# Adaptive modulation with the weights as left operand, x loaded first, and U's first k slices begun on seven banks between the modulation blocks

## Chip, cores and metric
The kernel runs on the 8 cores of one Trainium2 chip. Every core runs the same program on its own inputs. The metric is the device time in microseconds of the slowest core. The engines of a core are named as in the profile: PE (TensorE matmuls), PEld (its weight loads), DVE (VectorE), ACT (ScalarE), POOL (GpSimd) and SP (SyncE, which here only issues DMAs).

## What is computed
One block with adaLN modulation, a gated DeltaNet branch and an S5 branch. What matters here is its beginning: the modulation, the normalised and modulated input h, and the projection u_s5 of h, which feeds the S5 scan.

```python
mod = c @ w_ada[layer] + b_ada[layer]
shift, scale, gate = jnp.split(mod, 3, axis=-1)
h = rmsnorm(x) * (1.0 + scale[:, None, :]) + shift[:, None, :]
proj = h @ w_in[layer]
qkv, z_a, beta_in, a_in, u_s5, z_b, gate_a, gate_b = jnp.split(proj, split_idx, axis=-1)
...
y_b = s5_branch(u_s5, z_b, ...)
```

x is 1024 x 1024 in float32, c has 1024 values, w_ada is 1024 x 3072, and u_s5 has 512 columns. The S5 parameters (steps, angles, powers, tables) are computed from small inputs s5p, s5b, s5c and s5d.

## The kernel before
x comes in 8 tiles of 128 rows (n), D = 1024 is cut into 8 slices of 128 (k). The program is written engine by engine, with semaphores between them; each engine goes through its list in the order in which it is written. There is no planner: the written order is the order on each engine.

**Normalising and transposing x.** For each tile ACT squares and sums (L491), DVE turns the sum into a mean (L793), POOL raises it to -0.5 (L572), DVE scales the tile (`normalise`, L795), PE transposes it in 8 pieces (`transpose_x`, L627), and ACT copies the result into xT (`evict_x`, L484). xr holds 3 tiles; the loads of tiles 3 to 7 are issued by ACT as tiles become free.

**Modulation.** Four blocks f are needed here, shift and scale for each half of D (`ADA`). A block of w_ada is 1024 x 512, loaded in two pieces of 1 MB (u = 2f, 2f + 1) into the two places of wada. c, spread over 128 columns (cB), is the left operand, a piece's 4 slices of 128 x 512 the right one (`modulation`, L638): every row of the bank then holds the same 512 values. DVE brings them into columns: it multiplies by the identity, sums, adds the bias (`column_block`, L801 to L807), and adds one to the scale (`one_plus_scale`, L815).

**h and its two parts.** For each half of D, ACT multiplies xT by the scale (L507), DVE adds the shift (`shifted`, L878), ACT rounds to hH (L510), and DVE, or POOL for slices 4 and 6, writes hL = h - hH (`h_lo`, L343). The weights are split the same way: ACT writes wH (`split_hi`, L160), POOL wL (`split_lo`, L165). A product is then three matmuls (`product3`, L170 to L172).

**U.** For each slice k and each of 8 banks jr (every eighth position of the sequence, shifted by jr), one product3 is summed into bank jr: 8 x 8 x 3 = 192 matmuls of 512 columns. Banks 4 and 5 also serve the modulation, so U starts after the last block has been read (`ada_out`). At the end ACT copies the even banks (L524) and DVE the odd ones (L925) into un; PE transposes un in 32 pieces (L669); ACT (L527) and DVE (L928) copy the result into ug; then PE begins the S5 work (`weights`, L679), which needs all of ug and the first weights made by DVE (`first_weights`, L895 to L898).

**DVE's list** in this part: normalise 0 to 2; S5 angle and factor (L247 to L283); normalise 3; rotations (L289 to L292); normalise 4; column_block 0; normalise 5; powers (L301 to L311); normalise 6; the first table's start and its doubling by 2 (L834 to L850); column_block 1; normalise 7; doubling by 4; the first half of h; column_block 2; doubling by 8; column_block 3; the second half of h; the second table; two of the four sets of output powers; the first weights; three skip terms (L905); its copies of U and of the transposed U.

**POOL's list**: the 8 powers of -0.5, nine instructions on the S5 parameters (`s5_params_pool`, L224 to L232), split_lo 0 and 1, h_lo of slices 4 and 6, split_lo 2 and 3, two sets of output powers (L424 to L428), then the further weights (L603 to L607).

**SP's queue**: x 0 and 1, the constants, x 2, the four S5 inputs, pieces 0 to 3 of w_ada (each waiting for its place), the mask, pieces 4 to 7, tiles 0 to 2 of w, small inputs, tile 3 of w.

Of the kernel before, what the change touches and what calls it, by code (L numbers as in the profile page):

```python
# [73 lines left out]
RX, RA = 3, 2  # L74
# [20 lines left out]
def build_program(nc, a, out, g_dram):  # L95
    ctx = ExitStack()
    with ctx:
# [96 lines left out]
        def s5_step_size(act):  # L194
            act.wait_ge(s5_in, 64)
            act.activation(Q(DTT), s5p[:, 2, :], ACT.Exp).then_inc(par_act, 1)
# [14 lines left out]
        def s5_params_pool(pool, bscr):  # L211
            pool.wait_ge(par, PAR_FACTOR)
            pool.wait_ge(s5_in, 64)
# [4 lines left out]
            n = [0]  # L218
# [5 lines left out]
            link(pool.tensor_tensor(bbst[:, :, :], fi, bi, ALU.mult))  # L224
            link(pool.tensor_tensor(r_, fr, br, ALU.mult))
            link(pool.tensor_tensor(r_, r_, bbst[:, :, :], ALU.subtract))
            link(pool.tensor_tensor(i_, fr, bi, ALU.mult))
            link(pool.tensor_tensor(bbst[:, :, :], fi, br, ALU.mult))
            link(pool.tensor_tensor(s5b[:, 1, :, :], i_, bbst[:, :, :], ALU.add))
            link(pool.tensor_copy(s5b[:, 0, :, :], r_))  # L230
            link(pool.tensor_copy(bbst[0:PS, :, :], s5b[0:PS, 0, :, :]))
            link(pool.tensor_copy(bbst[PS:P, :, :], s5b[PS:P, 1, :, :]))  # L232
# [9 lines left out]
        def s5_angle(dve, link, n):  # L242
# [3 lines left out]
            dve.wait_ge(s5_in, 64)  # L246
# [69 lines left out]
        with ExitStack() as c1:  # L316
            s1 = sb_in(c1)
            xr = nc.alloc_sbuf_tensor_at("xr", [P, RX, D], F32, offset=h_at + KT // 2 * T * 4)
            tables = s1("tables", [P, 3 * D])
            xT = s1("xT", [P, KT, T])  # L320
            wada = s1("wada", [P, RA, KT // 2, CW])
# [10 lines left out]
            cB_done, ada_used, ada_out = sem("cB_done"), sem("ada_used"), sem("ada_out")  # L332
# [16 lines left out]
            cB = early[:, 7 * P:15 * P].rearrange("p (k t) -> p k t", k=KT)  # L349
            pick = early[:, 28 * P:32 * P].rearrange("p (q d) -> p q d", q=4)  # L350
# [79 lines left out]
            with nc.Block() as block:  # L430
                @block.sync
                def _(sp):
                    def load_ada(f):

                        m, half = ADA[f]
                        for r in range(2):
                            u = 2 * f + r
                            if u >= RA:
                                sp.wait_ge(ada_used, u - RA + 1)
                            sp.dma_start(wada[:, u % RA, :, :], a["wada"][2 * m + half][:, r * KT // 2:(r + 1) * KT // 2, :]).then_inc(ada_in[u % RA], 16)  # L440
# [1769 lines left out]
```

## Time and profile before
| what | value |
|---|---|
| runs shown | 714.1, 715.91, 715.93 us, median 715.91 |
| profiled execution | 712.58 us |
| its span on the slowest core (4) | 710.5 us |
| spans of the cores | 699.5 to 710.5 us |
| PE busy | 632.6 us (89% of the span) |
| DVE busy | 479.6 us (68%) |
| ACT busy | 262.4 us (37%) |
| POOL busy | 167.3 us (24%) |

The span runs from the first to the last instruction of a core; the profiled execution's own time is 2.1 us longer. A busy share is a mean over stages with different limits; which wait matters in a stage is read from the engines' order of time. The profile gives the granted clock of TensorE as a share of its full rate of 2.4 GHz: 0.50 is the 1.2 GHz level.

### The profile page before, as it was taken

The page shows a single profiled execution, that of the slowest core. Times are in us where ns is not written, and L with a number is a line of the kernel's source. Part 1 is how long each engine was busy: PE and PEld are TensorE (multiplying, and loading weights), DVE is VectorE, ACT ScalarE, POOL GpSimd, SP SyncE. Part 2 cuts the span into 40 slices and gives each one's busy share as a digit, 9 for nine tenths or more (in the row PEclk, how much of TensorE's full clock was granted, in tenths as well). Part 3 has the DMA queues.
Part 4 walks back from the last instruction along what each step waited for, and adds up shares of the span by engine and source line. Part 5 has one row for each costly group of instructions (what it writes and reads, how often), then busy time and mean ns, then how long its engine had stood idle before and what let it go on. Part 6 is the DMA issues. An engine that isn't in the chain of part 4 may idle for free. (4 is left out here: it accounts for less than half of the span.)

```text
span 710.5 us, 9913 instructions; the slowest of 8 cores (699.5 to 710.5 us)
## 1 busy us (share of the span) xinstructions
PE 632.6 (89%) x3482; PEld 476.5 (67%) x3482; DVE 479.6 (68%) x1303; ACT 262.4 (37%) x644; POOL 167.3 (24%) x130
## 2 busy tenths in 40 slices
PE   2849699599898899999999999999999999999974
PEld 2433599586485377877877887878778877575531
DVE  2689899847302225688888878888888788875132
ACT  3535410132031244644355345453563444322110
POOL 1023394473000113402213124032221211101000
PEclk9977688678886899999999999999999999999998
DMA  8846100013205383501203105021030030447573
GB/s 270 260 154 199 43 1 0 1 18 51 89 3 177 104 231 129 147 32 56 93 2 99 51 1 129 21 79 71 1 90 1 7 112 3 154 166 228 197 204 122
DMA packets 22787, 67.41 MB, mean 95 GB/s; under 512 B 7361, under 2 KB 7697, under 8 KB 21714
## 3 DMA queue, kind: packets, MB, share of 16 engines
q1 hardware_dynamic: 21216, 63.05, 29.2%
q10 hardware_dynamic: 1522, 3.72, 1.7%
q8 instruction: 28, 0.46, 0.3%
q14 instruction: 21, 0.17, 0.1%
HBM read 65.03 MB, written 0.56 MB: 92 GB/s over the span
## 5 line engine op out<-in xcount | busy, mean ns | idle before, releaser
L170 PE MATMUL ps<-hH,wH 128*128 128x512 f32 (+1 forms) x320 | 132.0, 412 | 1.6 <-PEq L1015 1.4
L172 PE MATMUL ps<-hH,wL 128*128 128x512 f32 (+1 forms) x320 | 118.5, 370 | 0.0
L171 PE MATMUL ps<-hL,wH 128*128 128x512 f32 (+1 forms) x320 | 118.1, 369 | 0.0
L165 POOL TENSOR_TENSOR wL<-raw,wH 128x1024 fp32r<-128x1024 f32 x27 | 65.5, 2429 | 176.3 <-ACT wH L160 176.3
L170 PEld LDWEIGHTS ps<-hH,wH 128*128 128x128 f32 x320 | 60.8, 190 | 10.9 <-issue 4.9
L172 PEld LDWEIGHTS ps<-hH,wL 128*128 128x128 f32 x320 | 60.3, 189 | 10.8
L1580 ACT ACTIVATE xs<-ps,cols 128x128 f32<-128x128 f32 x56 | 20.6, 367 | 118.1 <-PE ps L1433 118.0
L171 PEld LDWEIGHTS ps<-hL,wH 128*128 128x128 f32 x320 | 60.9, 190 | 4.3
L1758 DVE SCALAR_TENSOR_TENSOR kc<-cin_k,cw,kc 128x1024 f32<-128x1024 f32 x24 | 30.8, 1282 | 13.0 <-ACT kc L1513 12.4
L1706 POOL TENSOR_TENSOR dec<-dec,cst 128x128 f32<-128x128 f32 x8 | 3.6, 455 | 141.4 <-ACT dec L1558 141.4
L638 PE MATMUL ps<-wada,p 128*128 128x512 f32 x64 | 34.1, 691 | 2.2 <-DMA wada<-in_wada_dram 2.1
L1394 PE MATMUL ps<-R,X 64*64 64x64 f32 (+1 forms) x384 | 33.4, 238 | 2.3 <-ACT R L1587 2.3
L1394 PEld LDWEIGHTS ps<-R,X 64*64 64x64 f32 (+1 forms) x384 | 31.1, 154 | 5.3 <-ACT R L1587 3.9
L170 PE MATMUL ps<-wH,hH 128*128 128x512 f32 x64 | 28.6, 448 | 6.5 <-DVE p L801 6.5
L627 PE MATMUL ps<-cst,xr 128*128 128x128 f32 x64 | 12.7, 368 | 23.9 <-DVE xr L795 23.9
L160 ACT ACTIVATE wH<-raw 128x1024 fp32r<-128x1024 f32 x28 | 29.6, 1060 | 9.7 <-DMA eye<-in_eye_dram 5.6
L1241 PE MATMUL ps<-raw,hO 128*128 128x512 f32 x60 | 31.0, 607 | 0.2
L1758 DVE SCALAR_TENSOR_TENSOR vc<-cin_v,cw,vc 128x1024 f32<-128x1024 f32 x24 | 30.7, 1278 | 0.3
L1827 DVE TENSOR_TENSOR ps<-ps,R 128x8 f32<-128x8 f32 (+14 forms) x120 | 28.0, 233 | 4.1
L1829 DVE TENSOR_TENSOR R<-R,ps 128x8 f32<-128x8 f32 (+14 forms) x120 | 26.6, 222 | 4.1
L1433 PEld LDWEIGHTS ps<-rb,Y 128*128 128x128 f32 x112 | 19.2, 188 | 14.8 <-DVE rb L1881 6.8
L1881 DVE SCALAR_TENSOR_TENSOR rb<-ps,csc,vb 128x128 f32<-128x128 f32 x56 | 19.5, 349 | 14.2 <-PE ps L1415 14.0
(410 smaller groups left out, 1399.0 us busy)
## 6 DMA issues: line engine op xcount, KB each, us to landing
raw<-in_w_dram SPq DMA_DIRECT2D x63, 512.0 KB, 4.6
wada<-in_wada_dram SPq DMA_DIRECT2D x8, 1024.0 KB, 6.6
rg<-g_scratch SPq DMA_DIRECT2D x8, 512.0 KB, 7.2
gtan<-in_wgate_dram SPq DMA_DIRECT2D x8, 512.0 KB, 4.2
xr<-in_x_dram ACTq DMA_DIRECT2D x5, 512.0 KB, 8.5
kc<-in_w_dram SPq DMA_DIRECT2D x4, 512.0 KB, 8.5
xr<-in_x_dram SPq DMA_DIRECT2D x3, 512.0 KB, 6.7
Y<-in_w_dram SPq DMA_DIRECT2D x2, 512.0 KB, 9.5
```

Source lines behind the costliest of these rows:

```text
L160: act.activation(w_parts(t)[0], raw_of(t), ACT.Copy).then_inc(w_hi, 1)
L165: ins = eng.tensor_tensor(lo, raw_of(t), hi.bitcast(F32), ALU.subtract)
L170: pe.matmul(dst, lh, rh, start=first, stop=False)
L171: pe.matmul(dst, lh, rl, start=False, stop=False)
L172: return pe.matmul(dst, ll, rh, start=False, stop=last)
L638: mm = pe.matmul(ps[:, 4 + f % 2, :], cB[:, r * KT // 2 + k, :], wada[:, u % RA, k, :], start=(r == 0 and k == 0), stop=(r == 1 and k == K ...
L1241: mm = pe.matmul(acc_bank(name), hO[:, k, :], raw_of(t)[:, u % 2 * CW:(u % 2 + 1) * CW], start=(k == 0), stop=(k == KT - 1))
L1394: mm = pe.matmul(lev_y(g)[0:r, n, :], X[0:r, GT * g + n, 0:r], R[0:r, GT * g + n, :], start=True, stop=True)
L1580: act.activation(xs[:, :], AP, ACT.Copy, scale=col(h, C_ES, n)).then_inc(S["xs_done"], 1)
L1758: dve.scalar_tensor_tensor(acc[:, :], src[:, o + tap:o + tap + w], cw[:, h, SOFF[s] + tap:SOFF[s] + tap + 1], acc[:, :], ALU.mult, ALU.add ...
L1827: tt(row16(w), row16(w), N16[:, :, i:w].to_broadcast([P, NT, w]), ALU.mult).then_inc(S["sub_done"], 1)
L1829: tt(X16[:, :, 0:w], X16[:, :, 0:w], row16(w), ALU.add).then_inc(S["sub_done"], 1)
```

## The change
Modulation: a piece of w_ada is the left operand, in 16 squares of 128 x 128, and one column of c the right one, so that the bank receives the modulation as columns (`mod_at`): blocks 0 and 1 in four columns of banks 4 and 5, blocks 2 and 3 in columns of bank 7. DVE takes a block out with one instruction that adds bias and, for the scale, one. cB, pick and `one_plus_scale` are gone. x: xr holds all 8 tiles, in the place of hH; SP loads all of x, before w_ada. w_ada has six places: two in hL's lower half, wada's two (used twice) and two in hL's upper half. s5b now follows tile 0 of w, and s5c and s5d follow tile 2.

PE transposes all of x, does blocks 0 and 1, then slices 0 to 3 of U on banks 0 to 6, with block 2 after slice 1 and block 3 after slice 2; then, when the modulation has been read, slices 0 to 3 on bank 7, then slices 4 to 7 on all banks. ACT copies all eight banks of U, the first seven as each is finished. DVE normalises all tiles first; the S5 parameters follow; `column_block` 2 and 3 wait for all eight pieces. The doubling by 8 moves behind the second half of h. POOL's parameter work is cut in three, behind split_lo 0 and split_lo 1.

Places and sizes:

```diff
-RX, RA = 3, 2
+RX, RA = 4, 4
...
+            xr = nc.alloc_sbuf_tensor_at("xr", [P, NT, D], F32, offset=h_at)
+            ada_low, ada_high = (nc.alloc_sbuf_tensor_at(n, [P, 2, KT // 2, CW], F32, offset=h_at + (KT + k) * T * 4) for n, k in (("ada_low", 0), ("ada_high", KT // 2)))
...
+            ada_piece = [t[:, n, :, :] for t in (ada_low, wada, ada_high, wada) for n in range(2)]
...
+            mod_at = lambda f: ps[:, 4 + f, 0:4] if f < 2 else ps[:, 7, 4 * f:4 * f + 4]
```

SP's queue:

```diff
+                        if u >= RA:
+                            sp.wait_ge(ada_in[u % RA], 16)
+                        if u >= 6:
+                            sp.wait_ge(ada_used, u - 3)
+                        sp.dma_start(ada_piece[u], a["wada"][2 * m + half][:, r * KT // 2:(r + 1) * KT // 2, :]).then_inc(ada_in[u % RA], 16)
                     for n in range(2):
+                        load_x(n)
                     sp.dma_start(cst[:, :, :], a["cst"]).then_inc(k_in, 16)
+                    load_x(2)
+                    sp.dma_start(s5p[:, :, :], a["s5p"]).then_inc(small_in, 16)
+                    for n in range(3, NT):
+                        load_x(n)
+                    for u in range(4):
+                        load_ada(u)
                     sp.dma_start(mask[:, :], a["mask"]).then_inc(mask_in, 16)
+                    load_w(sp, 0)
+                    sp.dma_start(s5b[:, :, :, :], a["s5b"]).then_inc(s5_in, 16)
+                    for u in range(4, 6):
+                        load_ada(u)
+                    load_w(sp, 1)
+                    for u in range(6, 8):
+                        load_ada(u)
+                    load_w(sp, 2)
```

ACT:

```diff
+                        if n == 3:
+                            s5_step_size(act, small_in)
                     evict_x(NT - 1)
+                    s5_sines(act)
+                    s5_magnitudes(act)
...
+                        act.wait_ge(mod_done, 2 * (half + 1))
...
                     act.wait_ge(xT_done, NT)
+                    split_hi(act, 0)
                     scaled_and_split(0)
-                    split_hi(act, 0)
                     split_hi(act, 1)
                     scaled_and_split(1)
...
-                    for jr in range(0, STEP, 2):
+                    for jr in range(STEP):
+                        if jr < STEP - 1:
+                            act.wait_ge(u_full, jr + 1)
```

POOL:

```diff
-                    s5_params_pool(pool, bscr)
                     split_lo(pool, 0)
+                    pool.wait_ge(par, PAR_FACTOR)
+                    pool.wait_ge(s5_in, 16)
+                    s5_params_pool(pool, bscr, 0)
                     split_lo(pool, 1)
-                    for k in HL_POOL:
-                        h_lo(pool, k)
+                    s5_params_pool(pool, bscr, 1)
+                    s5_params_pool(pool, bscr, 2)
+                    h_lo(pool, HL_POOL[0])
                     split_lo(pool, 2)
+                    h_lo(pool, HL_POOL[1])
```

PE:

```diff
-                            for k in range(KT // 2):
-                                mm = pe.matmul(ps[:, 4 + f % 2, :], cB[:, r * KT // 2 + k, :], wada[:, u % RA, k, :], start=(r == 0 and k == 0),
-                                               stop=(r == 1 and k == KT // 2 - 1))
+                            for j in range(KT // 2):
+                                for k in range(KT // 2):
+                                    mm = pe.matmul(mod_at(f)[:, j:j + 1], ada_piece[u][:, k, j * P:(j + 1) * P],
+                                                   cT[:, r * KT // 2 + k:r * KT // 2 + k + 1], start=(r == 0 and j == 0 and k == 0),
+                                                   stop=(r == 1 and j == KT // 2 - 1 and k == KT // 2 - 1))
...
+                    for n in range(NT):
                         transpose_x(n)
+                    pe.wait_ge(small_in, 48)
+                    modulation(0)
+                    modulation(1)
+
+                    for k in range(KT // 2):
+                        wait_h(k)
+                        for jr in range(STEP - 1):
+                            u_part(k, jr)
+                        if k in (1, 2):
+                            modulation(k + 1)
+                    pe.wait_ge(mod_done, len(ADA))
+                    for k in range(KT // 2):
+                        mm = u_part(k, STEP - 1)
...
+                    for k in range(KT // 2, KT):
+                        wait_h(k)
+                        for jr in range(STEP):
+                            mm = u_part(k, jr)
+                            if k == KT - 1:
+                                mm.then_inc(u_full if jr < STEP - 1 else w_used, 1)
```

DVE:

```diff
-                        dve.wait_ge(ada_used, 2 * f + 2)
-                        dve.tensor_tensor(pick[:, :, :], ps[:, 4 + f % 2, :].rearrange("p (q d) -> p q d", q=4),
-                                          cst[:, IDENT:IDENT + 1, :].to_broadcast([P, 4, P]), ALU.mult).then_inc(ada_out, 1)
...
+                        dve.wait_ge(ada_used, 2 * f + 2 if f < 2 else 2 * len(ADA))
...
+                        dve.scalar_tensor_tensor(modT[:, c0:c0 + 4], mod_at(f), 1.0 if m == SCALE else 0.0, bada[:, c0:c0 + 4],
+                                                 ALU.add, ALU.add).then_inc(mod_done, 1)
...
+                    dve.wait_ge(small_in, 48)
...
-                    for n in range(3):
+                    dve.wait_ge(k_in, 16)
+                    for n in range(NT):
                         normalise(n)
-                    s5_angle(dve, link, n_par)
+                    s5_angle(dve, link, n_par, small_in)
                     s5_factor(dve, link, n_par, are, aim)
...
                     table_double(ct, st_, 2)
+                    column_block(0)
                     column_block(1)
...
                     h_lo(dve, KT // 2 - 1)
+                    table_double(ct, st_, 4)
                     column_block(2)
-                    table_double(ct, st_, 8)
                     column_block(3)
...
+                    table_double(ct, st_, 8)
                     table_start(ct2, st2)
...
-                    dve.wait_ge(w_used, TILE_ZB)
-                    for jr in range(1, STEP, 2):
-                        dve.tensor_copy(un[:, :, jr, :], ps[:, jr, :].rearrange("p (g i) -> p g i", i=GI)).then_inc(un_done, 1)
```

How the order moves, at three places. First PE, from its first instruction to the first product of U. Before (L627 are the transposes of x, L638 the modulation, L170 to L172 a product of U):

```order
L627 MATMUL ps<-cst,xr 128x128 x24
L638 MATMUL ps<-wada,p 128x512 x8
L627 MATMUL ps<-cst,xr 128x128 x16
L638 MATMUL ps<-wada,p 128x512 x8
L627 MATMUL ps<-cst,xr 128x128 x24
L638 MATMUL ps<-wada,p 128x512 x16
L170 MATMUL ps<-wH,hH 128x512
L171 MATMUL ps<-wL,hH 128x512
L172 MATMUL ps<-wH,hL 128x512
```

And now (L647 are the transposes, L657 the modulation; ada_low and wada are pieces of w_ada):

```order
L647 MATMUL ps<-cst,xr 128x128 x64
L657 MATMUL ps<-cT,ada_low 128x1 x32
L657 MATMUL ps<-cT,wada 128x1 x32
L170 MATMUL ps<-wH,hH 128x512
L171 MATMUL ps<-wL,hH 128x512
L172 MATMUL ps<-wH,hL 128x512
```

The transposes are no longer interrupted, and two of the four blocks are gone from this place, as products of one column. Second, PE at the end of slice 1 of U, now:

```order
L170 MATMUL ps<-wH,hH 128x512
L171 MATMUL ps<-wL,hH 128x512
L172 MATMUL ps<-wH,hL 128x512
L657 MATMUL ps<-cT,ada_high 128x1 x32
L170 MATMUL ps<-wH,hH 128x512
L171 MATMUL ps<-wL,hH 128x512
L172 MATMUL ps<-wH,hL 128x512
```

Block 2 stands between slices 1 and 2; block 3 stands in the same way behind slice 2. Third, DVE between the halves of h. Before (L343 is `h_lo`, L801 to L815 the extraction of a block, L845 to L850 and L827 to L830 the doubling by 8 and its rotation, L878 `shifted`):

```order
L850 TENSOR_TENSOR tables<-tables 128x32x8
L827 TENSOR_TENSOR q<-q 128x32
L828 TENSOR_TENSOR q<-q 128x32
L829 SCALAR_TENSOR_TENSOR q<-q 128x32
L830 TENSOR_TENSOR q<-q 128x32
L801 TENSOR_TENSOR p<-ps,cst 128x512
L805 TENSOR_REDUCE modT<-p 128x4
L807 TENSOR_TENSOR modT<-modT,bada 128x4
L815 TENSOR_SCALAR modT<-modT 128x4
L878 SCALAR_TENSOR_TENSOR xT<-mask,modT,xT 128x1024 x3
```

And now (L347 is `h_lo`, L833 the extraction, L865 to L870 a doubling, L847 to L850 its rotation, L891 `shifted`):

```order
L870 TENSOR_TENSOR tables<-tables 128x32x4
L847 TENSOR_TENSOR q<-q 128x32
L848 TENSOR_TENSOR q<-q 128x32
L849 SCALAR_TENSOR_TENSOR q<-q 128x32
L850 TENSOR_TENSOR q<-q 128x32
L833 SCALAR_TENSOR_TENSOR modT<-ps,bada 128x4 x2
L891 SCALAR_TENSOR_TENSOR xT<-mask,modT,xT 128x1024 x3
L347 TENSOR_TENSOR hL<-xT,hH 128x1024
L891 SCALAR_TENSOR_TENSOR xT<-mask,modT,xT 128x1024
L347 TENSOR_TENSOR hL<-xT,hH 128x1024
L865 TENSOR_TENSOR tables<-tables,q 128x256
```

Ahead of the last two column blocks there is now the doubling by 4 (128x32x4) instead of that by 8; the doubling by 8 (128x256) stands behind the second half of h, in front of the second table.

## Rows read from the trace of the kernel before

**Rows 1.** Spans and mean granted clock of the cores.

```profile
core 0: 699.5 us, clock 0.965
...
core 4: 710.5 us, clock 0.926
```

**Rows 2.** Order of time, PE, core 4: start us, us, what, [idle before <- releaser].

```profile
78.87 0.79 PE L170 MATMUL ps<-wH,hH 128*128 128x512 f32 x1 [6.53 <-DVE p L801]
...
84.06 0.43 PE L170 MATMUL ps<-wH,hH 128*128 128x512 f32 x1
...
131.06 0.43 PE L172 MATMUL ps<-wH,hL 128*128 128x512 f32 x1
...
139.31 6.73 PE L669 MATMUL ps<-cst,xT 128*128 128x128 f32 x32 [7.81 <-DVE xT L925]
...
146.92 1.25 PE L679 MATMUL ps<-cst,wada 128*128 128x128 f32 x8 [0.88 <-DVE xT L928]
```

**Rows 3.** Order of time, DVE, core 4.

```profile
59.82 2.48 DVE L878 SCALAR_TENSOR_TENSOR xT<-mask,modT,xT 128x1024 f32<-128x1024 f32 x2
...
75.34 0.43 DVE L847 TENSOR_TENSOR tables<-tables 128x256 f32<-128x256 f32 x1
...
78.08 0.69 DVE L801 TENSOR_TENSOR p<-ps,cst 128x512 f32<-128x512 f32 x1
...
79.72 0.17 DVE L815 TENSOR_SCALAR modT<-modT 128x4 f32<-128x4 f32 x1
...
136.78 2.47 DVE L925 COPY xT<-ps 128x512 f32<-128x512 f32 x4
```

**Rows 4.** The page's group of L638; order of time of PE and PEld, core 4.

```profile
L638 PE MATMUL ps<-wada,p 128*128 128x512 f32 x64 | 34.1, 691 | 2.2 <-DMA wada<-in_wada_dram 2.1
...
16.50 1.97 PE L627 MATMUL ps<-cst,xr 128*128 128x128 f32 x8 [2.42 <-DVE xr L795]
...
30.87 1.09 PE L627 MATMUL ps<-cst,xr 128*128 128x128 f32 x8 [2.29 <-DVE xr L795]
...
16.50 1.57 PEld L627 LDWEIGHTS ps<-cst,xr 128*128 128x128 f32 x8 [2.82 <-DVE xr L795]
```

**Rows 5.** Order of time, PEld, core 4, at the end of a head.

```profile
354.09 0.30 PEld L1422 LDWEIGHTS ps<-cst,qsq 128*128 128x128 f32 x2
354.31 0.30 PEld L1423 LDWEIGHTS ps<-qc,kc 128*128 128x128 f32 x2
```

**Rows 6.** Order of time, ACT, core 4: the square of x tile 2.

```profile
13.72 1.02 ACT L491 ACTIVATE ps<-xr 128x1024 f32<-128x1024 f32 x1
```

**Rows 7.** Stretches of DVE, core 4: from:to, length, DVE busy (instructions), PEclk, DMA share, GB/s.

```profile
16.36:18.75 2.39, 2.04 (x12) 1.00 1.01 353
20.77:25.03 4.26, 3.56 (x19) 1.00 0.68 213
26.55:29.22 2.67, 2.29 (x13) 1.00 0.95 235
33.72:41.20 7.48, 6.62 (x27) 1.00 0.86 300
42.71:47.30 4.59, 3.81 (x21) 0.53 0.42 173
```

**Rows 8.** Order of time, DVE and POOL, core 4.

```profile
52.50 1.31 DVE L846 TENSOR_TENSOR tables<-tables,q 128x128 f32<-128x128 f32 x1
...
70.12 4.90 POOL L165 TENSOR_TENSOR wL<-raw,wH 128x1024 fp32r<-128x1024 f32 x2 [10.83 <-ACT wH L160]
```

**Rows 9.** Stretches, cores 4 and 0: PE, PEld, DVE, ACT, POOL busy, PEclk, DMA share, GB/s.

```profile
144.00:145.00 1.00, 1.00 (x7) 1.00 (x6) 0.28 (x1) 0.47 (x1) 0.00 (x0) 0.50 0.00 0
...
146.00:147.00 1.00, 0.12 (x2) 0.11 (x2) 0.69 (x1) 0.15 (x1) 0.90 (x1) 0.81 0.00 0
...
140.00:240.00 100.00, 91.21 (x501) 63.57 (x501) 35.88 (x56) 25.16 (x45) 19.80 (x10) 0.78 0.29 79
...
140.00:240.00 100.00, 87.81 (x527) 60.55 (x528) 40.88 (x62) 27.16 (x46) 23.62 (x13) 0.94 0.29 84
```

More of the change, by code:

```diff
@@ L217, in s5_params_pool @@
             r_, i_ = bscr[:, 0, :, :], bscr[:, 1, :, :]
-            n = [0]
+            n = [3 * part]
             def link(ins):
@@ L223, in link @@
                 pool.wait_ge(bb_done, n[0])
[L224 to L232, printed above, removed]
+            if part == 0:
+                link(pool.tensor_tensor(bbst[:, :, :], fi, bi, ALU.mult))
+                link(pool.tensor_tensor(r_, fr, br, ALU.mult))
+                link(pool.tensor_tensor(r_, r_, bbst[:, :, :], ALU.subtract))
+            elif part == 1:
+                link(pool.tensor_tensor(i_, fr, bi, ALU.mult))
+                link(pool.tensor_tensor(bbst[:, :, :], fi, br, ALU.mult))
+                link(pool.tensor_tensor(s5b[:, 1, :, :], i_, bbst[:, :, :], ALU.add))
+            else:
+                link(pool.tensor_copy(s5b[:, 0, :, :], r_))
+                link(pool.tensor_copy(bbst[0:PS, :, :], s5b[0:PS, 0, :, :]))
+                link(pool.tensor_copy(bbst[PS:P, :, :], s5b[PS:P, 1, :, :]))
         def s5_links(dve, n):
@@ L432, in _, with load_x @@
                 def _(sp):
[L433 to L440, printed above, removed]
+                    def load_x(n):
+                        if n >= RX:
+                            sp.wait_ge(x_in[n % RX], 16)
+                        sp.dma_start(xr[:, n, :], a["x"][n]).then_inc(x_in[n % RX], 16)
@@ L443, in _ @@
                     sp.dma_start(cst[:, :, :], a["cst"]).then_inc(k_in, 16)
-                    sp.dma_start(xr[:, 2, :], a["x"][2]).then_inc(x_in[2], 16)
-                    for dst, n in ((s5p, "s5p"), (s5b, "s5b"), (s5c, "s5c"), (s5d, "s5d")):
-                        ap = dst[tuple([slice(None)] * len(a[n].shape))]
-                        sp.dma_start(ap, a[n]).then_inc(s5_in, 16)
-                    for f in range(2):
-                        load_ada(f)
-                    sp.dma_start(mask[:, :], a["mask"]).then_inc(mask_in, 16)
@@ L451, in _ @@
-                    for f in range(2, 4):
-                        load_ada(f)
-                    for t in range(RW):
-                        load_w(sp, t)
+                    load_x(2)
[4 more added lines that the diff above has]
+                        load_ada(u)
+                    sp.dma_start(mask[:, :], a["mask"]).then_inc(mask_in, 16)
```

97 lines of the change are left out of this document (32 added, 65 removed).

## Prediction

> **What bounds the kernel now.** I read the spans of the cores first: core 4 ends last, at 710.5 us, core 0 at 699.5 [rows 1]. The page says that PE is 89% busy, so I looked for the early stretch in which it is not. PE's order of time shows it: the first product of U starts at 78.87, after a wait for DVE; the last starts at 131.06; PE then waits 7.81 us for DVE until 139.31; the transposes of U follow, and the S5 work proper (L679) starts at 146.92 [rows 2]. Behind it PE has no such gap until 171, so I count a shift of 146.92 as a shift of the end. What holds 146.92 is DVE's own list: it finishes the last modulation column at 79.89, does the second half of h, its S5 tables and powers, and only at 136.78 begins its four copies of U, which end at 139.25 [rows 3]; four copies of the transposed U come after. So U's products, done 8 us earlier, have slack, and the list of DVE has none. A step that lets PE begin U sooner is worth something only if DVE begins that list sooner too.
>
> **The change, part by part.** I follow core 4, and call M the moment at which modulation(3) ends on PE: column_block(2) and (3) now both wait for all eight pieces, and in DVE's order everything from the second half of h on stands behind them. Before, DVE was past that point at 79.89.
>
> *Blocks as left operand.* Four blocks took 34.1 us, 8.5 each; its 32 products in the source are 64 instructions in the trace, so an f32 product counts as two [rows 4]. A block is now 32 products of one column: 64 loads of 128x128, one column each. Such a product stands in the trace once per head (L1422): its two loads start at 354.09, the next line's at 354.31, so 0.11 us a load at the full clock [rows 5]. That is 64 x 0.11 = 7.0 us a block, and 8.7 at 0.81 of that clock. At the 1.2 GHz level eight loads of the transposes took 1.57 us and their eight matmuls 1.97 [rows 4], 0.20 to 0.25 each; with 0.22 a block is 14.1. So the block saves little or loses. I take 10, nearer to 8.7: it begins at the clock that U has, and as each load is followed by a single column, I expect the clock to fall on the way; no row shows a long stream of this kind. The Trainium skill (TensorE: Matmul & The Clock Gate, LDWEIGHTS (loading the stationary operand)) gives a load as its columns divided by 1.2, 107 ns for 128, without regard to the clock; as an estimate by that page a block would be 6.8 us, M 6.4 earlier than below and the result 731. The loads at the 1.2 GHz level, 0.20 us, speak against it.
>
> *The extraction on DVE.* Multiply by the identity, reduce, add and add one (78.08 to 79.89 for the last block, 1.8 us [rows 3]) become one instruction on 4 columns; I count 0.4 us for the two blocks that now stand behind M.
>
> *x first.* All eight tiles now come before the blocks. But the S5 parameters, which filled DVE's waits between tiles, stand behind normalise(7). Pace: ACT's square of tile 2 starts at 13.72, its transposes end at 18.47, an eviction takes 1.0, and two tiles are in turn: 5.75/2 = 2.9 us a tile, or 2.4 where the transposes take 1.09 [rows 4, 6]. I take 2.7. normalise(0) now also waits for s5p, issued behind x2, so I let the first tile slip by 1 us: tile 2's square at 14.5, tile 7's at 28.0, normalise(7) done 2.7 later at 30.7.
>
> *The chain of small DVE instructions.* Angle 2.4 us, factor 4.3, rotations 2.7, powers 7.5, table start and doubling by 2 4.6; between angle and factor 2.0 of waiting for ACT's sines (18.75 to 20.77), and 0.5 more as ACT must evict tile 7 first [rows 7]. Sum 24.0: DVE reaches column_block(0) at 54.7. POOL's first split and first three parameter products now fall into this stretch, since that split stands behind ACT's magnitudes, which I place near 40. While POOL ran such products, a DVE instruction on 128x128 took 1.31 us, three times what one on 128x256 takes elsewhere (0.43); two splits took POOL 4.90 [rows 3, 8]. They take turns, so 2.45 + 3 x 1.3 = 6.4 us of POOL cost DVE between 0 and 6.4; I take 4.5. Column blocks 0.4: 59.6. (Blocks 0 and 1 on PE end between 46 and 61, beside this.)
>
> *U starts.* One scaling on ACT (1.0, as its other instructions of this size [rows 6]), two shifts (2.48) and a subtraction of the same size (1.2) on DVE [rows 3], 0.2 between: 64.5. That is 14.4 us before 78.87, and by itself worth nothing, as said above.
>
> *From there to M.* Slice 0 on seven banks is 21 matmuls: the first 12 take 5.2 us (78.87 to 84.06), the other 180 of U 0.263 each (47.0/179 from 84.06 to 131.06) [rows 2]: 7.6. Slice 1: 5.5. Block: 10. Slice 2: 6, a little of it at the low clock. Block: 10. M = 64.5 + 39.1 = 103.6. DVE has done its first half and the doubling by 4 by about 79 and then sits idle for some 24 us.
>
> *From M on.* Before, 146.92 - 79.89 = 67.0. Two column blocks: +0.4. The doubling by 8 comes behind M instead of before it: 6 x 0.43 + 4 x 0.22 = 3.5 undisturbed [rows 3, 7]. All eight copies of U go to ACT, bank by bank, so its transposes are over while DVE is still at its tables: from the end of the skip terms (136.78) to L679 it took 10.1, now 4 x 0.7 + 0.1 = 2.9, so -7.2. POOL's splits, subtractions and powers stand after M as before, and so does what they cost DVE. 67.0 + 0.4 + 3.5 - 7.2 = 63.7: L679 starts at 167.3. PE has been idle since its transposes (U ends near M + 41, and 7 us more), so it restarts at 1.2 GHz instead of 0.81: four us of work, +1.5. Together 168.8 - 146.92 = +21.9 us.
>
> **Sum.** The profiled execution took 712.6 us; 712.6 + 21.9 = 734.5. The runs shown have a median of 715.9, 3.3 more, so I give 738. The new order of DMAs adds nothing here: piece 6 needs only the first half of block 1 consumed, some 40 us before block 3 wants it, and tile 0 of w and s5b come right behind four pieces, before ACT's split. Were they late, the splits' cost would fall later, not vanish.
> Ends: low, POOL costs nothing (-4.5), blocks at 8.7 (-2.6), slice 2 at 5.5 (-0.5), tiles at 2.4 (-1.6), no slow restart (-1.5): 727; I go to 723, since the list behind M may meet POOL less. High, blocks at 14.1 (+8.2), slice 2 at 7.6 (+1.6): 748.
>
> **Rivals.**
> 1. *The clock holds through the blocks and POOL is mostly out of the way.* M between 93 and 99: +11 to +17, about 730. For it: the transposes alone, half of whose time is loads, ended with the granted clock up from 0.50 to 0.81 [rows 9]. Against: they move 128 columns per load, the blocks one.
> 2. *The blocks run at 1.2 GHz throughout, and so does the start of the slice after each.* M = 64.5 + 7.6 + 5.5 + 14.1 + 7.6 + 14.1 = 113.4: 9.8 more than the forecast, 748.
> 3. *Not slower: cores 2 to 5 keep the full clock.* From 140 to 240 core 4 was granted 0.78 and core 0 0.94 [rows 9]; this and U is most of the 11 us between their spans [rows 1]. If PE's thinner start kept all cores at full clock until 240, each would be like core 0, with M = 64.5 + 7 + 4.5 + 7 + 4.5 + 7 = 94.5 and L679 at 94.5 + 63.7 + 1.5 = 159.7, 12.8 late: 699.5 + 12.8 = 712.3, today's span within 0.3%, 717.7 by the median. It decides only if the drop never comes; a drop that returns within U gives back less than half. Against: 192 dense matmuls of U remain on every core.
>
> **Chances.** My forecast (+18 to +27) 0.50, rival 1 0.30, rival 2 0.12, rival 3 0.08. About 0.3% (2 us) is what a measurement of this kernel can tell from no change. Rival 3 lies around zero: 0.04 within 0.3%, 0.04 faster; all else, 0.92, is slower. The range 723 to 748 leaves out rival 3 and half of rival 2.
>
> **What would show it.** Right: a gap of 15 to 30 us on DVE ahead of the third modulation column, ended by PE; that column after 95; DVE's skip terms ending after 155, with ACT's eight copies of U over 10 us or more before; L679 10 to 25 us later than 146.92; U starting between 58 and 68. The loads of the new blocks 0.11 to 0.14 us apart speak for rival 1, 0.2 for rival 2. Wrong: that column before 85, or L679 waiting for U's last product, or the full clock on all cores through U.

## The result, and the profile after

The changed kernel took 732.48 us (median of 4, 728.72 to 734.1) beside 715.92 for the kernel before (714.1 to 717.81): a recorded ratio of 1.0258, with a 95% interval of 1.0188 to 1.0328. By the medians that is 16.6 us slower (their quotient is 1.0231, inside the interval); the prediction said 738, some 22 us slower. Set beside the kernel before a second time (after_again, below), it took 733.2, nearly the same, but the kernel before only 705.6, with every core granted 0.956 or more over the run in eight of its nine executions: a ratio of 1.0386 (1.0360 to 1.0412). Executions in the slower state, in which a die or the whole chip took visibly longer, are left out of these times, counts and ratios, here and below. What a comparison makes of the change depends on the clock that the kernel before is granted in it.

Spans and mean granted clocks of three cores of the profiled execution, which answer to [rows 1]:

```profile
core 0: 730.5 us, clock 0.918
...
core 4: 722.3 us, clock 0.923
...
core 7: 732.3 us, clock 0.918
```

Core 4, slowest before, is 11.8 us later; core 0 is 31.0 later. The cores are now much alike. PE of core 4 in order of time (start, busy us, instruction, idle time ahead of it and what ended it):

```profile
13.64 3.65 PE L647 MATMUL ps<-cst,xr 128*128 128x128 f32 x16 [13.64 <-DVE xr L826]
...
34.49 13.65 PE L657 MATMUL ps<-cT,ada_low 128*128 128x1 f32 x64
48.00 13.79 PE L657 MATMUL ps<-cT,wada 128*128 128x1 f32 x64
67.07 0.79 PE L170 MATMUL ps<-wH,hH 128*128 128x512 f32 x1 [5.28 <-DVE hL L347]
...
79.63 11.10 PE L657 MATMUL ps<-cT,ada_high 128*128 128x1 f32 x64
98.14 9.31 PE L657 MATMUL ps<-cT,wada 128*128 128x1 f32 x64
...
148.47 3.71 PE L700 MATMUL ps<-cst,xT 128*128 128x128 f32 x32 [0.69 <-ACT xT L539]
...
171.52 1.94 PE L710 MATMUL ps<-cst,wada 128*128 128x128 f32 x8 [19.33 <-DVE xT L939]
```

U starts 11.8 us earlier than in [rows 2] and its transposes (L700) start 9.2 later; then PE waits 19.33 us for DVE, and the first weight transposes (L710, once L679) start at 171.52 instead of 146.92. DVE of the same core shows why:

```profile
11.87 0.15 DVE L824 TENSOR_SCALAR ss<-ss 128x1 f32<-128x1 f32 x1 [11.87 <-DMA s5p<-in_s5p_dram]
...
31.92 0.75 DVE L826 TENSOR_SCALAR xr<-xr,rstd 128x1024 f32<-128x1024 f32 x1 [0.66 <-POOL rstd L587]
...
42.84 2.28 DVE L290 TENSOR_TENSOR q<-q 128x32 f32<-128x32 f32 x1
...
61.83 0.16 DVE L833 SCALAR_TENSOR_TENSOR modT<-ps,bada 128x4 f32<-128x4 f32 x1 [0.31 <-PE ps L657]
...
107.56 0.23 DVE L833 SCALAR_TENSOR_TENSOR modT<-ps,bada 128x4 f32<-128x4 f32 x2 [26.18 <-PE ps L657]
...
119.61 2.57 DVE L865 TENSOR_TENSOR tables<-tables,q 128x256 f32<-128x256 f32 x1
...
166.48 2.50 DVE L917 TENSOR_TENSOR q<-cst,s5d 16x128 f32<-16x128 f32 x3
168.91 2.46 DVE L939 COPY xT<-ps 128x512 f32<-128x512 f32 x4
```

It waits 26.18 us for the last modulation block, until 107.56; before, it was past that point at 79.89. Work that is ready stands behind that wait (the tables and powers, which e1 below runs ahead of it), and from there to the end of its list DVE has no gap but those for ACT within h. The granted clock, in stretches of core 4 and then of core 0 (from:to, length, busy PE, PEld, DVE, ACT, POOL, granted clock, DMA share, GB/s):

```profile
140.00:240.00 100.00, 73.82 (x505) 57.10 (x505) 62.00 (x96) 26.62 (x47) 31.73 (x19) 0.89 0.16 37
...
140.00:240.00 100.00, 73.80 (x512) 58.47 (x512) 62.46 (x97) 25.96 (x46) 33.42 (x20) 0.89 0.13 31
```

Before, core 4 had 0.78 here and core 0 had 0.94 [rows 9]; now the eight cores lie between 0.86 and 0.90. These 100 us don't hold the same work in the two kernels, since PE now idles until 171.52. From the first weight transposes to the first product of L1060 (now L1071) it does: 470 or 471 instructions of PE. Core 4 before and now, then core 0 before and now:

```profile
146.92:239.10 92.18, 84.29 (x470) 57.27 (x470) 33.12 (x52) 21.87 (x40) 18.98 (x10) 0.79 0.31 85
...
171.52:254.70 83.18, 74.12 (x471) 51.30 (x471) 34.87 (x52) 21.95 (x40) 19.33 (x10) 0.94 0.35 94
...
148.30:229.50 81.20, 72.84 (x471) 50.27 (x471) 33.94 (x52) 21.93 (x40) 18.98 (x10) 0.96 0.33 97
...
173.79:257.50 83.71, 74.73 (x471) 51.72 (x471) 34.79 (x52) 21.91 (x40) 19.33 (x10) 0.93 0.34 94
```

Core 4 gets 9.0 us back here at a granted clock of 0.94 instead of 0.79; core 0, which had its clock before, gets nothing back.

### The profile page after: what moved, and what is told of

It reads as the page before. It is cut to its first block and busy times, and to the rows that moved or that the text cites. A ratio compares the mean times of both kernels' runs of the same rounds, so it can differ in the third digit from the quotient of the medians.

```text
span 732.3 us, 10285 instructions; the slowest of 8 cores (722.3 to 732.3 us)
## 1 busy us (share of the span) xinstructions
PE 640.7 (87%) x3674; PEld 504.0 (69%) x3674; DVE 473.5 (65%) x1288; ACT 264.8 (36%) x648; POOL 166.0 (23%) x130
## 5 line engine op out<-in xcount | busy, mean ns | idle before, releaser
L170 PE MATMUL ps<-hH,wH 128*128 128x512 f32 (+1 forms) x320 | 132.0, 413 | 1.6 <-PEq L1026 1.4
L172 PE MATMUL ps<-hH,wL 128*128 128x512 f32 (+1 forms) x320 | 118.5, 370 | 0.0
L170 PEld LDWEIGHTS ps<-hH,wH 128*128 128x128 f32 x320 | 60.8, 190 | 10.9 <-issue 4.9
L172 PEld LDWEIGHTS ps<-hH,wL 128*128 128x128 f32 x320 | 60.3, 189 | 10.8
L170 PE MATMUL ps<-wH,hH 128*128 128x512 f32 x64 | 30.4, 474 | 10.3 <-DVE hL L347 5.3
L647 PE MATMUL ps<-cst,xr 128*128 128x128 f32 x64 | 14.5, 406 | 23.5 <-DVE xr L826 23.5
L1769 DVE SCALAR_TENSOR_TENSOR vc<-cin_v,cw,vc 128x1024 f32<-128x1024 f32 x24 | 30.7, 1278 | 0.3
L647 PEld LDWEIGHTS ps<-cst,xr 128*128 128x128 f32 x64 | 11.9, 212 | 25.7 <-issue 17.0
L170 PEld LDWEIGHTS ps<-wH,hH 128*128 128x128 f32 x64 | 21.1, 330 | 12.0 <-POOL wL L165 5.4
L171 PE MATMUL ps<-wL,hH 128*128 128x512 f32 x64 | 29.4, 459 | 0.0
```

The source lines that it names most:

```text
L170: pe.matmul(dst, lh, rh, start=first, stop=False)
L171: pe.matmul(dst, lh, rl, start=False, stop=False)
L172: return pe.matmul(dst, ll, rh, start=False, stop=last)
L647: tr = pe.transpose(ps[:, 2 * (n % 2) + k // 4, k % 4 * P:(k % 4 + 1) * P], xr[:, n, k * P:(k + 1) * P], ident)
L1769: dve.scalar_tensor_tensor(acc[:, :], src[:, o + tap:o + tap + w], cw[:, h, SOFF[s] + tap:SOFF[s] + tap + 1], acc[:, :], ALU.mult, ALU.add ...
```

## The experiments

Beside each other stand kernels of one comparison, which share the runs of the kernel before. There were three: in the first the kernel before took 716.9 us, in the second 706.8, in the third 705.6 (medians). Ratios are to it, as recorded; they are not exactly the quotients of the medians given here.

**Where does the time go: DVE's list, or PE's row?** Theory A is the prediction's: everything behind the last modulation block on DVE is late by as much as that block. Two edits shorten that path from opposite ends. The first moves work of DVE out from behind the block (e1; the lines leave their old place further down):

```diff
                     table_double(ct, st_, 4)
+                    table_double(ct, st_, 8)
+                    table_start(ct2, st2)
+                    table_double(ct2, st2, 2)
+                    table_double(ct2, st2, 4)
+                    dve.wait_ge(par_act, PAR_ACT)
...
                     column_block(2)
                     column_block(3)
```

> DVE's doubling by 8, second table and four power tables (measured 122.83 to 155.49 behind the last block in the changed kernel, some 15 us where POOL doesn't interfere) stand ahead of column_block(2), in DVE's wait of 26 us. Theory A (what counts is how long DVE's list is behind the last modulation block): that wait falls from 26 to about 10 us, the list behind it is 15 to 30 us shorter, and the first weight transposes start not when DVE is through but when ACT's copies of U are (155.8): 156 to 160 instead of 174.9, so 715 to 718 us instead of 732.5. Rival B (PE's own row is the bound: blocks and U's products): the first weight transposes stay past 170 and the time within 4 us of 732.5. Rival C (POOL only moves its interference to what now stands there): the output powers and first weights take twice their 9 and 5.4 us, first weight transposes at 163 to 168, 722 to 727 us.

> The tables in DVE's wait once more, beside the changed kernel itself: by the first weight transposes of its first profile (151.9 to 155.8 instead of 169.3 to 174.8) 15 to 19 us less than the changed kernel, ratio to it 0.974 to 0.980, and within 1% of the kernel before.

The first comparison left one execution, 720.0 us (715 to 718 forecast), and no ratio, so it was run again beside the changed kernel: 718.0 against 733.2, 15.2 less, 1.0182 of the kernel before (1.0159 to 1.0205). The lower end of A's forecast against the changed kernel holds (0.979); "within 1% of the kernel before" does not, since there that kernel took 705.6. In the first profile DVE's wait on core 4 is 12.28 us, ended by the same block at 108.49, and the first weight transposes start at 151.9 to 156.2 on the eight cores. B is out. C's mechanism is there, its price was not decisive: POOL now slows the first of the output powers (3.50 us at 120.56, 1.36 in the changed kernel).

```profile
108.49 0.23 DVE L833 SCALAR_TENSOR_TENSOR modT<-ps,bada 128x4 f32<-128x4 f32 x2 [12.28 <-PE ps L657]
...
120.56 3.50 DVE L426 TENSOR_TENSOR p<-s5c,ca 128x1152 f32<-128x1152 f32 x1
...
155.79 1.94 PE L710 MATMUL ps<-cst,wada 128*128 128x128 f32 x8 [2.34 <-DVE xT L939]
```

The second moves the block forward and delays U by it (e2):

```diff
-                    modulation(0)
-                    modulation(1)
+                    for f in range(len(ADA)):
+                        modulation(f)
...
-                        if k in (1, 2):
-                            modulation(k + 1)
```

> Blocks 2 and 3 stand right behind 0 and 1, none within U. Theory A: all four run at the 1.2 GHz level, 13.7 us each, so the last ends at 65.2 + 27.4 = 92.6 instead of 110.65; the first weight transposes start 64.1 behind it, at 156.7 instead of 174.9: 714 to 716 us. U starts at 93 instead of 70.4 and that costs nothing of its own. Rival B (PE's row is the bound): U starts 22 us later, its blocks cost 7.6 us more than amid U, and the end is 5 to 22 us later: 737 or more. A wait on DVE of about 8 us ahead of column_block(2) instead of 26 goes with A.

It took 715.4 us, 0.9981 of the kernel before (0.9954 to 1.0008). DVE's wait is 7.92 us and ends at 91.67; the first weight transposes start at 153.9 to 156.7 (156.7 forecast). Core 4:

```profile
91.67 0.23 DVE L831 SCALAR_TENSOR_TENSOR modT<-ps,bada 128x4 f32<-128x4 f32 x2 [7.92 <-PE ps L657]
...
156.73 1.94 PE L708 MATMUL ps<-cst,wada 128*128 128x128 f32 x8 [11.34 <-DVE xT L937]
```

U's first product waits until all four blocks are done, and that costs nothing that shows. So the place of blocks 2 and 3 amid U makes the greater part of the loss, and by way of DVE. Not all of it: the first weight transposes are still 5 to 10 us later, core by core, than in the profile before, and the kernel before, with 716.9 us, had the lower clock on most cores in this comparison.

**What does the left operand cost by itself?** The kernel before with this part alone (e5; PE's edit is the change's, in the old place, and DVE's four instructions become its one):

```diff
-                                mm = pe.matmul(ps[:, 4 + f % 2, :], cB[:, r * KT // 2 + k, :], wada[:, u % RA, k, :], ...
+                                    mm = pe.matmul(ps[:, 4 + f % 2, j:j + 1], wada[:, u % RA, k, j * P:(j + 1) * P], cT[:, ...
```

> The kernel before with one part of the change alone: weights as left operand with one column, the extraction on DVE as one instruction; order, transfers, U and its copies as before. Theory A: a block that follows an idle PE takes 10 to 13.7 us instead of 8.5, so the last of the four ends 6 to 16 us later, and all behind it: 720 to 730 us instead of 715.9. The Trainium skill (TensorE: Matmul & The Clock Gate, LDWEIGHTS (loading the stationary operand)) has a load of 128 columns take 107 ns at either clock; as an estimate by that page a block would take 6.8 us. Rival (a load costs the same at both levels of the clock, the 0.11 us of line 1422): a block is 7 us, DVE saves 1.4 us a block, and the time is 708 to 713 us.

It took 709.5 us, 0.991 (0.9878 to 0.9942): faster, in the rival's range, though the rival's price of a block is wrong and A's right. PE of core 4 in order of time, and below it three stretches of that core as above, the last with the work that core 4 did in 92.18 us before:

```profile
18.43 13.78 PE L639 MATMUL ps<-cT,wada 128*128 128x1 f32 x64 [1.28 <-DMA wada<-in_wada_dram]
...
84.95 0.79 PE L170 MATMUL ps<-wH,hH 128*128 128x512 f32 x1 [0.37 <-issue]
...
151.75 1.06 PE L681 MATMUL ps<-cst,wada 128*128 128x128 f32 x8 [0.88 <-DVE xT L917]
```

```profile
85.00:140.00 55.00, 48.68 (x192) 47.65 (x192) 50.43 (x53) 12.65 (x16) 31.62 (x19) 0.93 0.00 1
140.00:240.00 100.00, 86.42 (x511) 59.64 (x512) 43.50 (x63) 26.11 (x45) 26.18 (x13) 0.88 0.29 79
...
151.75:233.68 81.93, 73.58 (x471) 50.57 (x471) 33.91 (x52) 21.89 (x40) 18.98 (x10) 0.95 0.36 96
```

A block takes 13.78 us, 0.215 a load, at the 1.2 GHz level. The Trainium skill (TensorE: Matmul & The Clock Gate, LDWEIGHTS (loading the stationary operand)) gives a load as its columns divided by 1.2, 107 ns for 128, and names no clock with it; the measurement decides, and at this level it is twice that. U starts 6 us later than before and the first weight transposes 4.8 later, as A says; and yet the core's span is 707.7, 2.8 less. The rows give the clock as the reason: 0.93 from 85 to 140 on all eight cores and 0.88 to 0.92 from 140 to 240, where cores 2 to 5 of the kernel before had 0.78 to 0.79 and 0.78 to 0.81; and 81.93 us at 0.95 for what took core 4 92.18 at 0.79. That the left operand is what keeps the clock up isn't shown by this: the profile of the kernel before is that of another comparison.

**Is it the clock, then?** Two tests. First, PE of the kernel before is kept busy with idle one-column products ahead of U (e10):

```diff
                     pe.wait_ge(ada_out, len(ADA))
+                    for n in range(32):
+                        pe.matmul(ps[:, 6, 0:1], wada[:, 1, n // 4 % 4, n % 4 * P:(n % 4 + 1) * P], cT[:, n % KT:n % KT + 1], start=True, stop=True)
```

> The kernel before with 32 idle one-column products put ahead of U's first product (their result goes to a bank that U then overwrites): about 8 to 11 us more for PE, nothing for any other engine. U's products have 8 us of slack, so by the waits alone the first weight transposes start 2 to 4 us later (149 to 151) and the time is 717 to 721 us. Theory D (the left operand alone was faster because a stretch of one-column products lets the cores have a higher granted clock in U and behind it): the granted clock of 140 to 240 rises from 0.78 to 0.85 or more on cores 2 to 5 and the time is 713 us or less although PE does more. Rival (the left operand alone gained by what it took off DVE): the clock rows are as before and the time 717 or more.

710.7 us beside 706.8, a ratio of 1.0009 (0.9965 to 1.0053): no difference shown, though the quotient of the medians, 1.0055, lies at the upper end. The granted clock from 140 to 240 is 0.91 to 0.95 on all cores, as D has it, but that is no answer, since in this comparison 15 of the 21 executions of the kernel before had no core below 0.95 either. Beside those 15 (median 706.4) it is 4.3 us slower. The idle products took 13.78 us, not 8 to 11, and show U's slack: its first product on core 4 starts at 94.26, 15 us later than in [rows 2], and the first weight transposes only 5.4 later.

Second, the changed kernel beside the kernel before once more (after_again, no edit):

> The changed kernel itself, beside the kernel before once more. By the waits it loses 23 to 27 us on every core (first weight transposes at 169.3 to 174.8 instead of 146.4 to 148.3), but the comparison on record gave 16.6. Theory D (the rest is the granted clock: the slowest cores of the kernel before had 0.78 from 140 to 240, the changed kernel 0.86 to 0.90 on all): where the kernel before is granted 0.96 over the run on all cores (some 706 us, as beside the copies on ACT), the ratio is 1.030 to 1.038; where it is granted 0.92 (some 716 us), 1.020 to 1.028. Rival (the shorter loss is work that the change saves behind the first weight transposes): 1.020 to 1.028 in both.

1.0386 (1.0360 to 1.0412), in D's range or just above. The changed kernel takes 733.2 as before (732.5) and its granted clock from 140 to 240 is 0.86 to 0.89, as on record; only the kernel before differs, by 10 us. The rival is out: where the kernel before has the higher clock on its cores, the whole wait shows, 27.7 us.

**The term for ACT's copies of U** (the prediction's -7.2), in the kernel before:

```diff
-                    for jr in range(0, STEP, 2):
+                    for jr in range(STEP):
+                        if jr < STEP - 1:
+                            act.wait_ge(u_full, jr + 1)
...
-                    dve.wait_ge(w_used, TILE_ZB)
-                    for jr in range(1, STEP, 2):
-                        dve.tensor_copy(un[:, :, jr, :], ...
```

> The kernel before with one part of the change alone: all eight copies of U on ACT, each as soon as its bank is done. Theory A (the prediction's term of -7.2): ACT's copies end 1 to 2 us behind U's last product, U's transposes start near 133 instead of 139.3 and are over while DVE is at its skip terms, and the first weight transposes (146.92 before) start at 140 to 142: 5 to 7 us less, 709 to 711 us. Rival: the cores that then start the S5 products earlier do so at the lower granted clock (0.78 on cores 2 to 5 from 140 to 240), and the time falls by less than 3 us.

The transposes of U are over early and the first weight transposes start when DVE's copies end, 138.8 to 142.1 instead of 146.4 to 149.1:

```profile
129.81 3.72 PE L674 MATMUL ps<-cst,xT 128*128 128x128 f32 x32 [0.69 <-ACT xT L527]
141.22 1.94 PE L684 MATMUL ps<-cst,wada 128*128 128x128 f32 x8 [7.70 <-DVE xT L930]
```

The waits give 5.7 us on core 4, as A says, but the time is 704.3 beside 706.8: 0.9943 (0.9885 to 1.0001). Three of its executions took 699.3 to 701.3, with all cores at 0.96 or more, three 707.3 to 708.3, with one pair of cores at 0.93. So the saving is about as large as what a lower clock on one pair of cores costs. With the clock held equal it shows: against the median of 706.4 of the 15 executions of the kernel before with all cores at 0.95 or more, the median of those three, 700.7, is 5.7 less, as much as the wait.

With the left operand as well (e9 = e5 and e3):

> The kernel before with two parts of the change: weights as left operand (which alone measured 709.95 us) and ACT's copies of U, nothing else. Theory A: there PE waits for DVE's copies of U until 144.35 while U's last product is through at about 136, and the first weight transposes start at 151.75: with ACT's copies they start when DVE is through its skip terms and four copies, at 144 to 146, and the time is 702 to 705 us. Rival (the gain of the left operand was the granted clock's, and is lost when PE starts the next stage earlier): 708 to 711 us.

706.7 us, 0.9979 (0.9940 to 1.0018), between the two. The first weight transposes start at 143.5 to 147.3, about as A says, 0.7 to 5.5 us before those of the profile before, core by core. The gain that e5 had in the first comparison isn't there where the kernel before keeps its clock; e5 alone was not run beside it.

**Can the blocks keep the clock if they are dealt out among U's products?** (e6)

```diff
                         for jr in range(STEP - 1):
                             u_part(k, jr)
+                            if k in (1, 2):
+                                for n in range(32 * jr // 7, 32 * (jr + 1) // 7):
+                                    mod_product(k + 1, n)
```

> The changed kernel, with the one-column products of blocks 2 and 3 dealt out among the 14 products of U's slices 1 and 2, four or five behind each, instead of standing in a row. Theory A': in a row they lose the clock (10.84 and 9.02 us a block, where 64 x 0.11 is 7.0); dealt out they don't: the granted clock of 80 to 110 rises from 0.72 to 0.8 or more, both blocks together take 14 to 15 us instead of 19.9, the last ends 5 to 6 us earlier, and the time falls by as much, to about 727 us. Rival: a load followed by one column costs 0.14 to 0.17 us whatever stands around it: the time stays within 2 us of 732.5.

739.4 us, 1.0328 (1.0246 to 1.0410): 6.9 more than the changed kernel took in its own comparison, as neither side had it. PE of core 4, and DVE's wait for the last block:

```profile
77.59 0.60 PE L170 MATMUL ps<-wH,hH 128*128 128x512 f32 x1
78.02 0.46 PE L171 MATMUL ps<-wL,hH 128*128 128x512 f32 x1
78.28 0.63 PE L172 MATMUL ps<-wH,hL 128*128 128x512 f32 x1
78.71 1.70 PE L660 MATMUL ps<-cT,ada_high 128*128 128x1 f32 x8
80.27 0.78 PE L170 MATMUL ps<-wH,hH 128*128 128x512 f32 x1
80.84 0.63 PE L171 MATMUL ps<-wL,hH 128*128 128x512 f32 x1
81.27 0.63 PE L172 MATMUL ps<-wH,hL 128*128 128x512 f32 x1
81.70 2.12 PE L660 MATMUL ps<-cT,ada_high 128*128 128x1 f32 x10
...
116.36 0.23 DVE L837 SCALAR_TENSOR_TENSOR modT<-ps,bada 128x4 f32<-128x4 f32 x2 [35.13 <-PE ps L660]
```

After two groups the clock is at the 1.2 GHz level, and stays there for both slices: ten one-column instructions take 2.12 us and the dense products beside them start 0.43 to 0.58 apart instead of 0.25. In the mixture the dense products run at the lower level too; the one-column products don't ride on them. The granted clock of 74 to 116 is 0.55 on this core (1.00 until 78.2, 0.50 from 78.3 on), and 0.82 in the 9 us behind, when only U's products are left. The last block is done 8.8 us later than in the changed kernel (116.36, 107.56), and DVE's list with it.

**The start.** The prediction gave the wait for s5p 1 us. Without it (e4):

```diff
-                    dve.wait_ge(small_in, 48)
                     n_par = [0]
```

> The changed kernel, with DVE's wait for s5p moved from ahead of the first tile to the S5 angle, where s5p is read; nothing else. Theory A: the first normalise starts when x0's square is done instead of when s5p lands (15.27, 8.06 to 8.67 in the kernel before), everything up to U's first product moves 3.5 to 5.5 us forward, and so does all that stands behind it: 3 to 5 us less than the changed kernel beside it (ratio to it 0.993 to 0.996). Rival (the tiles arrive at the pace that counts, or blocks 0 and 1 wait for their weights): under 1.5 us less.

730.5 beside 733.2, 2.8 us less, between the two: on core 4 the first normalise starts at 10.67 instead of 11.87, and what it waits for last is now the constants' landing, a wait that the change also moved ahead of the first tile. Over the eight cores U's first product starts at 64.7 to 66.8, in the changed kernel at 66.5 to 70.4.

**All three edits** (e8: tables ahead, blocks first, no wait for s5p):

> Three edits to the changed kernel together: blocks 2 and 3 right behind 0 and 1, DVE's tables ahead of column_block(2), and normalise(0) no longer waiting for s5p. Theory A: the first tile starts 4 us earlier, the last block ends at 88 to 92, U's last product near 140, DVE's list behind the last block is 12 us of h and about 20 to 28 us of powers and weights: first weight transposes at 144 to 149 instead of 174.9 (before: 146.4 to 148.3), 704 to 711 us. Rival (each edit gave the same 17 us, and U on PE is then the bound): 152 to 156, as in either alone, and 714 to 718 us.

> The three edits together once more, beside the changed kernel itself: 25 to 29 us less than it, and 0.990 to 1.000 of the kernel before (0.995 measured).

704.7 beside 706.8, 0.9950 (0.9916 to 0.9985), and in the other comparison 704.6 beside 705.6 and 733.2: 0.9972 (0.9941 to 1.0003), 28.7 us less than the changed kernel. The first weight transposes start at 141.4 to 143.0 in the first profile, right behind U's own transposes, for which DVE's last copies now wait, so PE is what ends last there:

```profile
137.69 3.71 PE L698 MATMUL ps<-cst,xT 128*128 128x128 f32 x32 [0.69 <-ACT xT L539]
142.28 1.06 PE L708 MATMUL ps<-cst,wada 128*128 128x128 f32 x8 [0.88 <-DVE xT L936]
```

In the first of the two comparisons this is a little faster than the kernel before; in the second it can't be told from it. The first weight transposes come 3 to 7 us earlier than in the profile before, core by core, but from there to the end the eight cores take 555 to 562 us, where its cores 0, 1, 6 and 7 took 551 to 556; where those some 5 us go was not followed up.

## Why the prediction was right, point by point

Core 4, by the prediction's steps:

| step | forecast | measured |
|---|---|---|
| last normalise done | 30.7 | 32.7 |
| column blocks 0 and 1 done | 59.6 | 62.0 |
| U's first product | 64.5 | 67.07 |
| blocks 2 and 3 amid U | 10, 10 | 11.10, 9.31 |
| column blocks 2 and 3, M | 103.6 | 107.56 |
| M to the first weight transposes | 63.7 | 63.96 |
| first weight transposes | 167.3 | 171.52 |

- **The bound** was right: the first product of U came 11.8 us earlier and was worth nothing, because DVE's list behind the last block didn't begin earlier, but 27.7 later. e1 and e2 give back 15 to 17 us each by that list alone (e2 against the 732.5 of another comparison).
- **Blocks** at 10 us amid U: right on average, and the clock fell on the way, as expected. It was a guess, though, since no row showed such a stream. Block 2, and the start of slice 2 behind it, in stretches of core 4:

```profile
79.60:82.00 2.40, 2.40 (x23) 2.37 (x22) 1.65 (x5) 0.00 (x0) 1.00 (x2) 1.00 0.00 0
82.00:85.00 3.00, 3.00 (x18) 3.00 (x18) 0.00 (x0) 0.00 (x0) 0.00 (x0) 0.57 0.00 0
85.00:90.60 5.60, 5.60 (x28) 5.60 (x28) 0.00 (x0) 0.00 (x0) 0.00 (x0) 0.50 0.00 0
90.60:95.80 5.20, 5.20 (x13) 4.17 (x14) 0.00 (x0) 0.00 (x0) 0.00 (x0) 0.50 0.00 0
```

  Slice 2 therefore took 7.55 us (90.59 to 98.14), not 6: that half of rival 2 came true. Blocks 0 and 1 take 13.65 and 13.79, the 1.2 GHz end of the range; they end at 61.8 on core 4, just as DVE arrives (a wait of 0.31 us).
- **The load at the 1.2 GHz level** was taken from transposes at 16.50 [rows 4], for which [rows 7] has a granted clock of 1.00; those rows didn't show the level. The price holds: in the changed kernel eight transposes take 1.97 us, their loads 1.57, at a granted clock of 0.50 (27 to 29 us, core 4).
- **First tile** 1 us late: too little. On core 4 it starts at 11.87, before at 8.67, so 3.2 late; the 2.2 not counted are most of the 2.6 by which U starts after the forecast. 1.2 of the 3.2 are the wait for s5p (e4); what stands ahead then is the wait for the constants.
- **POOL's first products** at 4.5 us: the chain from the last normalise to the second column block took 29.3, forecast 28.9, with one rotation at 2.28 us instead of 0.19.
- **From M on**: the sum was right, the terms less so. From the end of h to the end of the skip terms DVE took 49.3 us (119.61 to 168.91), and before 44.1 (92.70 to 136.78), so 5.2 more where 3.5 was counted. The doubling by 8 by itself takes 16.0 (119.61 to 135.60), now that POOL is at work beside it (2.57 us where 0.43 was counted); the second table, which met POOL's work before, is some 10 us shorter in exchange.
- **ACT's copies**, -7.2: right. From the end of the skip terms to the first weight transposes it is now 2.6 us, counted 2.9, before 10.1; e3 has 5.7 on core 4 by itself.
- **"I count a shift of 146.92 as a shift of the end"** is the step that failed in the first comparison. The first weight transposes are 24.6 us later on core 4 (forecast 20.4 and 1.5 for a slow restart), but its end only 11.8: from there to the end it takes 550.8 us, before 563.6. Of these 12.8 us, 9.0 lie in the stretch with the same work, at a granted clock of 0.94 in place of 0.79, as rival 3 had it, only with the late list ahead. On core 0, which had its clock before, 25.5 us at this place became 31.0 at the end. Before, the four cores of lower clock took 561 to 564 us from there, the other four 551 to 556; now all eight take 551 to 558. So the slowest core went from a slow-clocked one to any one, +21.8 us between the profiled spans. Where the kernel before kept its clock the step holds: 27.7 us.
- **Luck**: that the profiled execution took 734.1 us, where the sum gave 734.5, is in part luck. The shift at the first weight transposes was larger than forecast, and the clock gave part of it back. The 3.3 us then added for the runs shown didn't recur: the changed kernel's profiled execution is its slowest, 1.6 above the median, and so 738 became 732.5.

What stays open is why cores 2 to 5 had the lower clock in the kernel before on record, and whether thin work of PE ahead of U prevents it: e5's rows fit that, e10 could not test it, and no trace of the kernel before was kept from the three comparisons.

## What to carry to other kernels

Letting an engine start earlier gains nothing when a later stage waits for another engine's list. Look in that list for its last long wait, and for what stands behind the wait and doesn't need it. Here the blocks that DVE waits for had been put amid PE's dense products; the same blocks ahead of U, or the tables ahead of the wait, were worth 15 to 17 us each. And before one percent is put down to an edit, look at the granted clock of each core: the kernel before itself moved by 10 us from the first comparison to the second, on the same chip.

## What was not expected of the hardware

- A load of a 128x128 float32 square that is followed by one column takes 0.21 us at the 1.2 GHz level and 0.11 at 2.4. In a long stream of such products the clock fell or stayed low: 64 of them behind the transposes run at 0.50 for all of their 13.65 us, and four such blocks in a row (e2) for 54 us; block 2, begun at 1.00, was at 0.50 for its second half; and dealt out among dense products (e6) both ran near it, 0.55 over 42 us.
- The lower clock comes in pairs of cores. In the first profile cores 2 to 5 had it; in the three executions of e3 that had it, it was 4 and 5, 2 and 3, and 6 and 7; the kernel before ran with it on none, two, four, six or all eight. The Trainium skill (TensorE: Matmul & The Clock Gate, Seeing it yourself) describes a limiter that takes a whole die to 13/16 of the full clock; the size agrees (0.81 from 147 to 197 us on core 4 of the kernel before), the whole die does not.
- At the start of a profile the granted clock says little: in the kernel before it stands at 1.00 for core 4 from 10 to 42 us, while eight transposes take 1.97 us at 16.50 and 1.09 at 30.87 [rows 4].
